# Router products from unnormalised rows in a two-layer diffusion backbone

**Profile.** How to read it: one execution, slowest core, us unless ns; L and a number is a source line. 1 busy time by engine, 2 the same in 40 slices (tenths; PEclk the granted TensorE clock), 3 DMA queues, 4 the chain that set the end, 5 groups by cost and what they waited for, 6 DMA issues and landing times.

```text
span 1049.2 us, 15187 instructions
## 1 busy us (share of the span) xinstructions
PE 953.4 (91%) x5824; PEld 513.4 (49%) x5824; DVE 555.9 (53%) x1271; ACT 342.3 (33%) x725; POOL 91.2 (9%) x90
## 2 busy tenths in 40 slices
PE   3899998999989999999799998799999999998982
PEld 1565676554544444443236667565454443444431
DVE  5624315785674353544468454486674354443547
ACT  2221012461224433433333213264223443433331
POOL 0250000100320000000007000000220000000000
PEclk9999999999999999999989999999999999999987
DMA  9979999504297999999938224011279799999961
GB/s 318 421 284 385 416 386 379 208 22 160 118 378 308 399 422 420 421 419 421 421 129 349 63 83 164 1 61 59 123 306 399 314 422 420 421 420 421 420 285 62
DMA packets 47506, 305.02 MB, mean 291 GB/s; under 512 B 5971, under 2 KB 6228, under 8 KB 14644
## 3 DMA queue, kind: packets, MB, share of 16 engines
q1 hardware_dynamic: 40524, 275.67, 64.6%
q0 software_dynamic: 6208, 26.06, 6.8%
q10 hardware_dynamic: 688, 2.17, 0.7%
HBM read 298.93 MB, written 4.95 MB: 290 GB/s over the span
## 4 chain that ended last, share of the span: by engine, by line
PE 72%; DVE 12%; DMA 11%; issue 2%; ACT 2%; DVEq 1%; SPq 0%; ACTq 0%
PE bank L1080 19%; PE bank L963 8%; PE bank L1183 6%; PE bank L1059 6%; PE bank L797 6%; DMA ring<-in_moe_gate_up 4%; PE bank L776 4%; DMA ring<-in_w_mod 3%; PE bank L808 3%; PE bank L698 3%; DMA region_k<-in_moe_down 2%; PE bank L906 2%; PE bank L849 2%; PE bank L680 2%; PE bank L952 1%
## 5 line engine op out<-in xcount | busy, mean ns | idle before, releaser
L963 PE MATMUL bank<-ring,act_t 128*128 128x512 f32 x192 | 84.1, 594 | 0.0
L1528 ACT ACTIVATE arena<-bank 128x384 f32<-128x384 f32 x64 | 31.2, 490 | 134.9 <-PE bank L1059 134.7
L1059 PE MATMUL bank<-sel,h_hi 128*128 128x384 f32 x192 | 69.2, 361 | 3.6 <-DVE sel L2111 3.6
L1080 PE MATMUL bank<-ring,arena 128*32 128x512 f32 x480 | 58.2, 602 | 8.9 <-DMA ring<-in_moe_gate_up 5.5
L1059 PE MATMUL bank<-sel,h_lo 128*128 128x384 f32 x192 | 64.8, 338 | 0.0
L963 PEld LDWEIGHTS bank<-ring,act_t 128*128 128x128 f32 x192 | 35.8, 190 | 43.6 <-issue 43.6
L1059 PEld LDWEIGHTS bank<-sel,h_hi 128*128 128x128 f32 x192 | 36.0, 187 | 36.7 <-issue 30.6
L797 PE MATMUL bank<-act_t,ring 128*128 128x384 f32 x160 | 52.3, 487 | 0.0
L1080 PE MATMUL bank<-arena 128*32 128x512 f32 x384 | 47.8, 599 | 3.3 <-DVE arena L2143 3.3
L1183 PE MATMUL bank<-y_hi,selT 128*128 128x512 f32 x108 | 46.7, 433 | 0.0
L776 PE MATMUL bank<-ring,act_t 128*128 128x256 f32 x192 | 44.1, 391 | 2.5 <-DVE act_t L1755 2.5
(11 more groups left out here) (356 smaller groups left out, 1787.4 us busy)
## 6 DMA issues: line engine op xcount, KB each, us to landing
ring<-in_moe_gate_up SPq DMA_DIRECT2D x60, 1024.0 KB, 10.8
region_k<-in_moe_gate_up SPq DMA_DIRECT2D x40, 1024.0 KB, 10.2
ring<-in_w_mod SPq DMA_DIRECT2D x33, 1024.0 KB, 9.6
ring<-in_moe_down SPq DMA_DIRECT2D x32, 1024.0 KB, 11.6
arena<-in_moe_down SPq DMA_DIRECT2D x28, 1024.0 KB, 11.1
arena<-in_moe_gate_up SPq DMA_DIRECT2D x16, 1024.0 KB, 11.1
ring<-in_w_in SPq DMA_DIRECT2D x9, 1024.0 KB, 14.8
ring<-in_w_out SPq DMA_DIRECT2D x8, 1024.0 KB, 5.0
```

Source lines behind the costliest of these rows:

```text
L963: mm = pe.matmul(ps[2 * t + half][:, :], act_t[:, 2 * c + k, t * P:(t + 1) * P], w[:, k, half * 512:(half + 1) * 512], start=(c == 0 and k ...
L1059: mm = pe.matmul(ps[gather_bank(o, k)][:, 0:TOK], src[:, t, k * P:(k + 1) * P], sel[:, t, :, :].rearrange("p v n -> p (v n)"), start=(t == ...
L1080: return pe.matmul(out[r, :], stationary[:, r], moving, start=start, stop=stop, tile_position=(0, UNIT * j), skip_group_check=True)
L1528: act.activation(xg[:, first:first + VISITS, k, :], ps[gather_bank(o, k)][:, 0:TOK].rearrange("p (v n) -> p v n", n=P), ACT.Copy)\
```

**Starting point.**

| | before |
|---|---|
| median of 3 runs | 1057.02 us (1051.01 to 1060.02) |
| profiled execution, its own time | 1051.0 us |
| span of the profiled execution | 1049.2 us |
| TensorE (PE) busy | 953.4 us, 91% of the span |
| VectorE (DVE) busy | 555.9 us, 53% |
| ScalarE (ACT) busy | 342.3 us, 33% |
| GpSimd (POOL) busy | 91.2 us, 9% |
| chain that ended last | PE 72%, DVE 12%, DMA 11%, issue 2%, ACT 2% |
| mean DMA rate | 291 GB/s |

**Task.**

```python
mod = (jax.nn.silu(cond) @ p['w_mod'] + p['b_mod']).reshape(cond.shape[0], 1, 6, D)
sh1, sc1, g1, sh2, sc2, g2 = [mod[:, :, i] for i in range(6)]
...
x = layer_norm(ALPHA * x + g1 * mixed, p['ln1_g'], p['ln1_b'])
h = x * (1 + sc2) + sh2
x = layer_norm(ALPHA * x + g2 * hier_moe(h, p), p['ln2_g'], p['ln2_b'])
...
# hier_moe, t = the rows of h
g_logits = t @ p['moe_w_gr'] + p['moe_b_gr']                              # 4 groups
e_logits = einsum('td,dge->tge', t, p['moe_w_er']) + p['moe_b_er']        # 4 x 8 experts
# the best group, the two best experts in it, their softmax weights, then 32 experts of width 256
```

**Change tried.** The router no longer reads h. TensorE turns the unnormalised rows x, each half as soon as its residual sum is there, and multiplies them with weights that VectorE scaled beforehand by ln1_g * (1 + sc2), one set for context and one for latent rows. Mean and deviation of a row are applied to the 36 logits: logits = (x @ W') * rstd + (colsum(W') * (-mean * rstd) + shift @ wr + bias). For that, GpSimd's queue loads sh2, sc2, ln1_g and ln1_b as 48 rows of 128, TensorE turns them, VectorE makes the 144 columns router_w, and TensorE sums these over their rows with a product against ones (row_sums). The subtraction of high from full rows (low_rows) of tiles 0 and 1, the order of ScalarE's work and the number of idle products change as well.

```diff
-BEFORE_ROWS, BEFORE_COUNTS, BEFORE_GATHER, BETWEEN_LAYERS = 1, 7, 4, 3
+BEFORE_COUNTS, BEFORE_GATHER, BETWEEN_LAYERS = 6, 4, 3
...
 # queue of the experts' weights, chunk 5
                     sp.wait_ge(s["lg_raw"], at("lg_raw", l))
+                    sp.wait_ge(s["route_rows"], at("route_rows", l))
...
 # GpSimd, ahead of later_half(l)
+            for c in range(2):
+                pool.dma_start(to_turn[16 * c:16 * c + 16, :], mod_dram[l, c, 3 * D:5 * D].rearrange("(q n) -> q n", n=P))\
+                    .then_inc(s["turn_in"], 16)
+            pool.dma_start(to_turn[32:40, :], a["ln1_g"][l].rearrange("(q n) -> q n", n=P)).then_inc(s["turn_in"], 16)
+            pool.dma_start(to_turn[40:48, :], a["ln1_b"][l].rearrange("(q n) -> q n", n=P)).then_inc(s["turn_in"], 16)
...
 # TensorE
             w_out(0, 1)
+            pe.wait_ge(s["turn_in"], 64 * (l + 1))
+            pe.transpose(ps[7][:, 0:48], to_turn, ident[0:48, 0:48]).then_inc(s["mod_turned"], 1)
             pair_out(HEADS // 2 - 1)
+            def row_sums():
+                pe.wait_ge(s["weighted"], at("weighted", l))
+                for k in range(K8):
+                    mm = pe.matmul(ps[7][:, P:P + 144], ones, router_w[:, k, :], start=(k == 0), stop=(k == K8 - 1))
+                mm.then_inc(s["row_sums"], 1)
-            def h2_turned(t):
-                pe.wait_ge(s["h2"], at("h2", l, t + 1))
-                for half in range(2):
+            def h2_turned(t, halves=(0, 1)):
+                for half in halves:
+                    pe.wait_ge(s["x_half"], at("x_half", l, 2 * t + half + 1))
                     for k in range(4):
-                        mm = pe.transpose(ps[2 * t + half][:, k * P:(k + 1) * P], h[:, t, (4 * half + k) * P:(4 * half + k + 1) * P], ident)
+                        mm = pe.transpose(ps[2 * t + half][:, k * P:(k + 1) * P], x[:, t, (4 * half + k) * P:(4 * half + k + 1) * P], ident)
...
                         if half == 0:
                             mm.then_inc(s["out_half"], 1)
+                            if t == 1:
+                                row_sums()
...
+            h2_turned(2, (0,))
             router(0)
+            h2_turned(2, (1,))
             router(1)
-            idle_products(BEFORE_ROWS, 0)
-            h2_turned(2)
             router(2).then_inc(s["lg_raw"], 1)
             idle_products(BEFORE_COUNTS, 0)
...
 # ScalarE; rows_normed(t) waits for the turning of tile t, then normed_rows(base, t)
-            norm(base, 0)
+            root(base, 0)
+            h2_turned(0)
+            rows_normed(0)
             root(base, 1)
-            h2_turned(0)
-            normed_rows(base, 1)
             high_rows(0)
             high_rows(1)
             h2_turned(1)
+            h2_turned(2, (0,))
             root(base, 2)
-            h2_turned(2)
+            h2_turned(2, (1,))
+            rows_normed(1)
             high_rows(2)
-            normed_rows(base, 2)
+            rows_normed(2)
...
 # VectorE, ahead of fuse_rows
+            dve.wait_ge(s["mod_turned"], at("mod_turned", l))
+            link(dve.tensor_copy(turned_cols, ps[7][:, 0:48]))
...
+            link(dve.scalar_tensor_tensor(of_scale, mods[:, :, 1, :], 1.0, both_kinds(turned_cols[:, 32:40]), ALU.add, ALU.mult))
+            link(dve.scalar_tensor_tensor(of_shift, mods[:, :, 1, :], 1.0, both_kinds(turned_cols[:, 40:48]), ALU.add, ALU.mult))
+            link(dve.tensor_tensor(of_shift, of_shift, mods[:, :, 0, :], ALU.add))
+            dve.tensor_tensor(router_w.rearrange("p k (q e) -> p k q e", q=4), wr.unsqueeze(2).to_broadcast([P, K8, 4, 36]),
+                              fused_cols.rearrange("p (q k) -> p k q", q=4).unsqueeze(3).to_broadcast([P, K8, 4, 36]), ALU.mult)\
+                .then_inc(s["weighted"], 1)
             fuse_rows(dve, link, later_rows, lat_shift, region_q[:, 0:D])
...
+                    if t == TT - 1 and half == 0:
+                        low_rows(0)
+                        low_rows(1)
...
-            dve.wait_ge(s["h2T_raw"], at("h2T_raw", l, 4))
-            low_rows(0)
-            low_rows(1)
+            dve.wait_ge(s["row_sums"], at("row_sums", l))
+            link(dve.tensor_tensor(shift_rows, ps[7][:, P + 72:P + 144].rearrange("p (c n) -> p c n", c=2),
+                                   rows[:, 896:932].unsqueeze(1).to_broadcast([P, 2, 36]), ALU.add))
+            centre = rt[:, M_AT:M_AT + 108].rearrange("p (t n) -> p t n", t=TT)
+            dve.wait_ge(s["ln_scale"], norms(l, 1, TT))
+            for t in range(TT):
+                c = min(t, 1)
+                last = dve.scalar_tensor_tensor(centre[:, t, :], ps[7][:, P + 36 * c:P + 36 * c + 36], st[:, 76 + t:77 + t],
+                                                shift_rows[:, c, :], ALU.mult, ALU.add)
+            last.then_inc(s["route_rows"], 1)
             dve.wait_ge(s["lg_raw"], at("lg_raw", l))
             link(dve.tensor_tensor(logits, ps[6][:, 0:108].rearrange("p (t n) -> p t n", t=TT),
-                                   rows[:, 896:932].unsqueeze(1).to_broadcast([P, TT, 36]), ALU.add))
+                                   st[:, 124:127].unsqueeze(2).to_broadcast([P, TT, 36]), ALU.mult))
+            dve.wait_ge(s["route_rows"], at("route_rows", l))
+            link(dve.tensor_tensor(logits, logits, centre, ALU.add))
```

More of the change, by code:

```diff
@@ L149 @@
     sc_raw=8, mx=8, pexp=8, pn=8, pT_raw=16, pT=16, pv=4, oT=4, out_raw=2, out_half=2,
-    x1=3, h2=3, h2T_raw=6, h2T=6, lg_raw=1, oh=1, lg_sh=1, lg_exp=1, cum_raw=2, tgt=1, regs=2,
+    x1=3, h2=3, x_half=6, mod_turned=1, weighted=1, row_sums=1, route_rows=1, h2T_raw=6, h2T=6, lg_raw=1, oh=1, lg_sh=1, lg_exp=1, cum_raw=2, tgt=1, regs=2,
 )
@@ L369, in build @@
     iota = cst[:, C_IOTA:C_IOTA + P]
+    R_AT = ARENA - MOD_GROUPS * 512
+    to_turn = ropeT[0:48].rearrange("p c n -> p (c n)")[:, 384:512]
+    router_w = arena[:, R_AT:R_AT + K8 * 144].rearrange("p (k n) -> p k n", k=K8)
+    turned_cols = arena[:, R_AT + 1152:R_AT + 1200]
+    fused_cols = arena[:, R_AT + 1200:R_AT + 1232]
+    shift_rows = arena[:, R_AT + 1280:R_AT + 1352].rearrange("p (c n) -> p c n", c=2)
     s = {name: sem(name) for name in PER}
-    for name in ("x_in", "cst_in", "cols_in", "cols_raw", "cols_out", "cols", "last_normed", "cond_in", "mlp_in", "taps_in", "dft_in", "cT", "mod_zero", "bmod_in", "mod_sum", "mod_out",
+    for name in ("x_in", "cst_in", "cols_in", "turn_in", "cols_raw", "cols_out", "cols", "last_normed", "cond_in", "mlp_in", "taps_in", "dft_in", "cT", "mod_zero", "bmod_in", "mod_sum", "mod_out",
                  "ln_var", "ln_std", "ln_scale", "normed", "pool_step", "chunk_done", "small_in", "cache_in",
@@ L623, in _ @@
                 pool.wait_ge(s["mod_out"], 16 * MOD_OUTS * (MOD_GROUPS - 2))
+            if l > 0:
+                pool.wait_ge(s["mod_turned"], at("mod_turned", l - 1))
+            for c in range(2):
[3 more added lines that the diff above has]
+            pool.dma_start(to_turn[40:48, :], a["ln1_b"][l].rearrange("(q n) -> q n", n=P)).then_inc(s["turn_in"], 16)
             later_half(l)
@@ L1007, in router @@
                 pe.wait_ge(s["h2T"], at("h2T", l, 2 * t + 2))
+                c = min(t, 1)
                 for k in range(K8):
-                    mm = pe.matmul(ps[6][:, t * 36:(t + 1) * 36], act_t[:, k, t * P:(t + 1) * P], wr[:, k, :],
+                    mm = pe.matmul(ps[6][:, t * 36:(t + 1) * 36], act_t[:, k, t * P:(t + 1) * P], router_w[:, k, 36 * c:36 * c + 36],
                                    start=(k == 0), stop=(k == K8 - 1))
@@ L1510, in _, with rows_normed @@
             base = norms(l, 1, 0)
-            norm(base, 0)
+            def rows_normed(t):
+                act.wait_ge(s["h2T_raw"], at("h2T_raw", l, 2 * t + 2))
+                normed_rows(base, t)
+            root(base, 0)
+            h2_turned(0)
+            rows_normed(0)
             root(base, 1)
-            h2_turned(0)
-            normed_rows(base, 1)
             high_rows(0)
@@ L1996, in _, with both_kinds, low_rows @@
             dve.wait_ge(s["mod12_in"], 64 * (l + 1))
+            dve.wait_ge(s["mod_turned"], at("mod_turned", l))
+            link(dve.tensor_copy(turned_cols, ps[7][:, 0:48]))
+            mods = turned_cols[:, 0:32].rearrange("p (c a k) -> p c a k", c=2, a=2)
+            of_scale, of_shift = (fused_cols[:, 16 * i:16 * i + 16].rearrange("p (c k) -> p c k", c=2) for i in range(2))
+            def both_kinds(ap):
+                return ap.unsqueeze(1).to_broadcast([P, 2, K8])
+            link(dve.scalar_tensor_tensor(of_scale, mods[:, :, 1, :], 1.0, both_kinds(turned_cols[:, 32:40]), ALU.add, ALU.mult))
[4 more added lines that the diff above has]
+                .then_inc(s["weighted"], 1)
             fuse_rows(dve, link, later_rows, lat_shift, region_q[:, 0:D])
+            def low_rows(t):
+                dve.wait_ge(s["h_hi"], TT * l + t + 1)
```

(8 more changed lines are left out.)

**After the run.** The edit cost 0.63% of the run time.

| | before | after |
|---|---|---|
| median of 20 runs each | 1053.97 us (1050.91 to 1060.02) | 1060.17 us (1057.24 to 1065.92) |
| ratio, 95% interval | | 1.0063 (1.0045 to 1.0080) |
| profiled execution, its own time | 1051.0 us | 1058.67 us |
| span of the profiled execution | 1049.2 us | 1056.8 us |
| PE / DVE / POOL busy | 953.4 / 555.9 / 91.2 us | 956.7 / 571.8 / 97.0 us |

The change makes the kernel 6.2 us slower by the medians. The two profiled spans lie 7.6 us apart, and not all of that is the change: already 1.8 us of it stands at 232 us, ahead of the first changed instruction on TensorE. It arose by 41 us, mostly at 36 to 40 us, where TensorE's granted clock was 0.55 in the changed kernel's execution and 1.00 in the other; 0.5 us of it is a later landing of weights.

The account below looks back on a forecast made before the run. The bound was the chain from the last output projection to the first gathered products, once in each of two layers. 2 x (2.2 - 0.5) = 3.4 us on 1057 us gave 1060 us, range 1051 to 1068 us.

Parts of the forecast that it names:

- The column sums: Inside TensorE's full projection stretch, sixteen 144-column products cost 1.9 us; with turning the modulation rows, 2.2 us charged per layer.
- The scaling of the weights on VectorE: Ahead of VectorE's first projection tile, scaling the weights was expected to be absorbed by slack.
- The earlier logits: Behind the projection, transposes and router products take 8.1 us; with 0.3 us more on VectorE, about 1.1 us gained.
- That the gain is lost to GpSimd's rows: In the choice of experts, four rows, about 6 to 15.5 us after the projection, hold three comparisons; it ends no earlier.
- the term that left 0.5 us of gain per layer: Behind the projection, 0.5 us of gain was left per layer, set against the 2.2 us charge.
- The way to the slower side: Held choice idles TensorE 4 to 5 us, its clock falls, about 5 us of gathering lost per layer: 1070 us.
- The way to the faster side: If GpSimd's rows miss the choice of experts, the gain is 2.5 us per layer and the time 1052 us.

**Why the forecast was right, and where it was not.**

**Main cause.** The change pays twice in each of two layers, and its gain is held back. First, the column sums of the scaled weights put 1.96 us of products into the stretch in which TensorE is the limit; with the turning of the 48 modulation rows the projection ends 2.15 us later. Second, turning the unnormalised rows moves two of GpSimd's instructions of 128x1024 (the norm's gain and offset of tile 1, called rows here) behind the turning, onto the choice of experts, whose small VectorE operations they hold. The tail, from the end of the projection to VectorE's first operation behind the last selection matrix, grew by 0.75 and 1.36 us: the held choice eats the earlier logits and leaves TensorE idle for 3.2 us, behind which its first products run at a lower clock. Together that is 2 x 2.15 + 0.75 + 1.36 = 6.41 us, beside 6.20 us measured, and two thirds of it is the longer projection. With tile 1's rows left out the tail shrank by 2.83 and 2.46 us and the ratio to the kernel before fell from 1.0063 (1.0045 to 1.0080) to 1.0020 (0.9996 to 1.0044); with the sums folded on VectorE alone it was 1.0034 (1.0001 to 1.0067); with both 0.9980 (0.9956 to 1.0004).

**The column sums: right.** The forecast priced them from the 512-column product of the kernel before at 1.9 us, 2.2 us with the turning. They took 1.96, and the projection's end moved by 2.15 us in both layers. The forecast charged this in full, and so it is: the lag of 4.71 us behind the first tail was still 4.67 us some 140 us later, amid the experts' weights. Folding the sums on VectorE took 2 x 1.71 us from TensorE and brought 3.1 us by the ratios, 3.2 us by the medians where tile 1's rows were left out too; each of these steps alone is close to the noise.

**The scaling of the weights on VectorE: right that it costs nothing, with less to spare than thought.** VectorE was idle for 8.77 us before its first projection tile and is not idle there now (it waits 9.11 us ahead of the scaling, for the turned rows), yet TensorE never waited for it. But GpSimd's rows of tile 0 now meet the modulation of tile 1, whose two passes took 3.12 and 3.25 us in place of 1.28: with the 2.34 us of subtracting high from full rows that the change puts there too, 0.72 us of VectorE's 3.84 us of idle time ahead of the last half are left.

**The earlier logits: right.** A gain of about 1.1 us was forecast. VectorE's first operation on the logits began 8.2 us after the projection in place of 9.6 us in the second layer (8.8 in place of 10.5 us in the first), and one more operation follows, which the forecast put at 0.3 us.

**That the gain is lost to GpSimd's rows: right in kind, too small in size.** The forecast had four rows from 6 to 15.5 us after the projection and three comparisons held; the rows ran from 5.3 to 15.1 us and three operations were held, the first of them the new sum of the logits itself. The start of TensorE's counts behind the choice did not depend on the logits: it came 18.64 to 18.70 us after the projection in both layers of the changed kernel, of the one with folded sums and of the one with nine idle products, while the logits came anywhere from 7.0 to 8.8 us after it. It follows the last row, by 3.62 us in both kernels.

The step that failed is the term that left 0.5 us of gain per layer: the tail grew by 0.75 and 1.36 us. The start of the counts moved by -0.32 and +0.64 us, since the last row ended that much earlier or later. The rest, 1.07 and 0.72 us, is the clock of the counts, which the forecast had only in its slower side and at nothing in its sum. So 3.4 us of forecast became 6.2 us. That the forecast time fits far better than that difference is luck: it was counted from a median of three runs, 1057.02 us, and 20 runs gave 1053.97 us, which makes up for the 2.8 us that the difference lacks.

**The way to the slower side: half true.** It was that TensorE stands idle for 4 to 5 us, its clock falls, and 5 us of gathering run at half speed. The gap was 3.21 and 3.17 us, the clock fell to 0.50 and 0.61 over the counts, and six of their products took 1.47 and 1.31 us in place of 0.83; the first gather ran as before (0.34 us a product, but for its first products). With three more idle products the gap was 0.60 and 2.20 us and the counts took 0.83 us again. The price is 1.1 and 0.7 us, not 5 us a layer.

**The way to the faster side: the mechanism is there, its condition was not.** It was that GpSimd's rows miss the choice. With the rows of tiles 1 and 2 left out the counts began 12.5 and 12.2 us after the projection in the changed kernel and 14.8 and 15.4 us in the one before. How these two compare as whole kernels stays open: 1048.22 and 1046.84 us do not part them.

**What to carry to other kernels.**

Work that is moved ahead of a norm or a copy to shorten a chain also moves what had to wait for the old data: look where the displaced rows of every engine land, above all GpSimd's on a chain of small VectorE operations. An earlier start of such a chain was worth nothing here while its end was set by the last GpSimd row that ran beside it. A helper product that is small beside the whole still cost its full length where TensorE is the limit, 1.96 us a layer; with the eight blocks summed on VectorE first, TensorE's part took 0.25 us. And where an engine's gap grows, look at the products right behind it: the slow counts were most of what the tail lost.

**What the runs showed of the hardware.**

A small VectorE operation with two inputs in SBUF that starts while one of GpSimd's 128x1024 instructions (a row) runs ends with that row, within 0.2 us: 108 elements a partition took 1.90 us and 12 took 2.00 us, where 12 take 0.17 us beside no row. One with an input in PSUM does not wait: the product of the logits took 0.27 us at 779.31 us, inside a row that ran from 779.04 to 781.38 us, and reductions, which have one input, took 0.17 us. The Trainium skill, "SBUF — State Buffer", section "Who interferes with whom", says the same: a VectorE instruction with two SBUF inputs contends with a GpSimd instruction that reads SBUF, and one with at most one SBUF input, outside the modes that use both ports, does not. This case's traces agree, with the 2.00 and the 0.27 us above.

Not expected was how little fits between two rows. GpSimd starts its next row within 0.1 us, and what comes through depends on which engine is first: at 783.78 us the operation after a held one ran in 0.17 us, as the next row began at 783.79 us. In the kernel with folded sums the same operation began at 779.87 us, 0.11 us behind a row's start, and took 2.27 us. It holds the other way too: beside VectorE's two 1024-column passes of 3.12 and 3.25 us, a row took 3.20 us in place of 2.34.

TensorE's clock fell without any idle time. A granted clock of 1.00 is the upper of its two levels (2.4 GHz) and 0.50 the lower (1.2 GHz); a figure between them is a stretch that had both. In the second layer of the changed kernel it was granted 0.83 in the 8.2 us of turning and router products, busy throughout, and 1.00 over the same products in the run with nine idle products, where the last 32 took 3.66 us in place of 4.90. That the same code met both levels is left unexplained; it changed the time of the logits by 1.2 us and, as the choice was held, nothing behind it.

The counts, right behind the idle time, were granted 1.00 after gaps of 0.60, 1.41 and 2.20 us, 0.61 after 3.17 us, and 0.50 after 3.21 and 4.76 us, whether the products ahead of the idle ones had been granted 1.00 or less.
